# Head pairs in the K/Q transposes and two far blocks per score group in a block-sparse attention layer

## The chip, the cores and the metric

The kernel runs on the 8 cores of one Trainium2 chip (two dies of four cores). All cores run the same program on their own data; nothing is exchanged. The time is that of the slowest core in device microseconds. The profile is one execution, shown for the slowest core, number 4.

## What is computed

The reference is one layer of a hybrid decoder over x of shape (2, 8192, 1024). What matters here is the projection and the attention (the pooling branch, the merge and the feed-forward part are left out):

```python
h = rms_norm(x, norm1_g) * (1 + scale1) + shift1
q, k, v, p, g_attn, g_pool = split(h @ w_in)        # q, k, v: 8 heads x 64
q = rms_norm(heads(q), q_norm_g); k = rms_norm(heads(k), k_norm_g)
# attention over blocks of 256 keys: each query sees its own block causally, and of
# the blocks before it the 3 with the largest q . mean(k of the block)
gate = where(past, einsum('bhsd,bhnd->bhsn', q, k_mean), -inf)
_, sel = top_k(gate, 3)
logits = q . k / 8 + rel_bias[t5_bucket(distance)]   # selected blocks and own block
attn = softmax(logits) @ v
```

The relative bias is one constant beyond a distance of 128, so it cancels in the softmax for every block but a query's own and the one before it ("near" blocks). Those two get a table added; all earlier ones ("far" blocks) do not.

## The kernel before

Each core owns 2048 queries of one batch element and works on a window of 8192 keys that ends with them (tokens before the sequence are masked). It goes through five phases, each closed by `P.emit()`, behind which all engines meet. Phase 0 makes the modulation vectors. Phase 1 (stageA, stageB, stageC in lines 491 to 589) takes 64 tiles of 128 tokens. stageA normalises a tile and transposes it in bf16. stageB multiplies it by the K and V weights, and for the last 17 tiles also by those of Q and of the pooling input, sixteen matmuls of 512 columns for two outputs; headnorm normalises K (and Q) per head into `knp` and `qnp`, which are f32 here. stageC of the tile before transposes each of the 8 heads by itself, f32, 128x64 to 64x128 (lines 551 to 553, and 565 to 567 for Q), and adds the tokens of each head up with eight f32 one-column matmuls (lines 554 to 556), from which the block means of K come. ScalarE copies the 64x1024 result to `Kst` or `Qst` with the norm gain as scale, and every four tiles a transfer on SP's queue stores it in device memory (KS, QS). For every four Q tiles, sixteen gate tiles of eight matmuls follow.

Phase 2 (lines 606 to 712) goes through the 8 heads. Per head it loads K, V and Q; then for 17 query tiles a mask is built: a matmul of Q with the K means, six small VectorE operations that pick the three best blocks, an f32 transpose through TensorE (line 662) and a copy of 32x128 by ScalarE into rows 64 to 95 of `Qaug` (line 663). The mask thus enters the scores as 32 more rows of the contraction, against a one-hot of the block in `Kaug`. All 17 copies carry one key, so the scores of a head wait for the last of them. Then 9 chunks of queries follow (one of 128, eight of 256). For chunk ci with own block b = 23 + ci, all blocks 0 to b are taken; far blocks are 0 to b - 2. `S_of(n)` (line 676) issues two score matmuls of a block into one of three PSUM banks; the scores of block n + 1 are issued ahead of the exp of block n. Far blocks go straight through exp on ScalarE (line 701); near ones first get the table added on VectorE (line 697), into one of two buffers `tmpS`. Two matmuls (line 704) then add the block's values into an output bank, of which there are two. At a chunk's end VectorE copies the output, takes a reciprocal, an f32 matmul with `shiftm` moves it across partitions, and a product is stored.

The order on each engine is not that of the program. `Prog.schedule` (line 108) plans each phase ahead: of the next 48 operations of each engine it takes the one that can start first on planned durations, the earlier in the program if two are equal. A wait for another engine is planned as 0.35 us, one for the same engine as 0.1 us (also between two matmuls that write the same bank), a matmul of 256 columns as 0.141 us, and a change of TensorE's mode (rows, columns, f32 or not, transpose or not) as 0.4 us. A change of mode is a real wait in the program too: `emit` makes TensorE wait for its own last instruction (line 168).

Every matmul is recorded at helper line 329, every transpose at 333, activations at 337, copies at 361 or 363, transfers at 342 and two-operand VectorE operations at 345.

## Time and profile before

| | us |
|---|---|
| median of 3 runs | 3157.69 (3149.74 to 3157.78) |
| the profiled execution | 3154.41 |
| span of its slowest core | 3152.9 |
| TensorE matmul busy in it | 2574.7 (82%) |
| ScalarE busy | 1750.4 (56%) |
| VectorE busy | 1136.1 (36%) |

"Busy" is the time in which an engine has an instruction in work. Matmuls are pipelined: one of 256 columns is recorded as some 0.27 us long while the next starts 0.11 us after it, so distances between starts tell more than durations. The clock in a row is the share of TensorE's full clock that was granted; it has two levels, 1.2 and 2.4 GHz. A row of the timeline merges instructions of the same kind that follow each other: its first number is the start of the first, its second the time from there to the end of the last.

### The profile page before, as it was taken

The page shows a single profiled execution, that of the slowest core. Times are in us where ns is not written, and L with a number is a line of the kernel's source. Part 1 is how long each engine was busy: PE and PEld are TensorE (multiplying, and loading weights), DVE is VectorE, ACT ScalarE, POOL GpSimd, SP SyncE. Part 2 cuts the span into 40 slices and gives each one's busy share as a digit, 9 for nine tenths or more (in the row PEclk, how much of TensorE's full clock was granted, in tenths as well). Part 3 has the DMA queues.
Part 4 walks back from the last instruction along what each step waited for, and adds up shares of the span by engine and source line. Part 5 has one row for each costly group of instructions (what it writes and reads, how often), then busy time and mean ns, then how long its engine had stood idle before and what let it go on. Part 6 is the DMA issues. An engine that isn't in the chain of part 4 may idle for free. (4 is left out here: it accounts for less than half of the span.)

```text
span 3152.9 us, 51499 instructions; the slowest of 8 cores (3129.9 to 3152.9 us)
## 1 busy us (share of the span) xinstructions
PE 2574.7 (82%) x16231; PEld 1422.3 (45%) x16344; DVE 1136.1 (36%) x2108; ACT 1750.4 (56%) x3272; POOL 166.2 (5%) x127
## 2 busy tenths in 40 slices
PE   7689998988669797979797979796566667999499
PEld 3345555444335454545454545454322223444144
DVE  0346563222042323232323232322133324888411
ACT  0256665554259696969696969696121115777300
POOL 0000000000000000000000000000001111111022
PEclk9879898999779898989898989898577778999799
DMA  9854342221320101010101000002322213343523
GB/s 292 200 128 121 102 121 63 74 74 47 102 73 1 32 1 32 1 32 1 31 2 31 1 18 1 1 1 42 63 72 80 81 47 52 38 38 37 93 94 107
DMA packets 131684, 191.50 MB, mean 61 GB/s; under 512 B 56480, under 2 KB 101920, under 8 KB 127520
## 3 DMA queue, kind: packets, MB, share of 16 engines
q1 hardware_dynamic: 75376, 158.18, 17.0%
q0 software_dynamic: 56048, 30.02, 7.7%
q8 instruction: 143, 2.34, 0.3%
q14 instruction: 117, 0.96, 0.1%
HBM read 172.97 MB, written 45.22 MB: 69 GB/s over the span
## 5 line engine op out<-in xcount | busy, mean ns | idle before, releaser
L329 PE MATMUL psum<-arena 128*128 128x512 bf16 (+7 forms) x14799 | 2360.0, 307 | 419.7 <-ACT arena L337 54.8
L329 PEld LDWEIGHTS psum<-arena 128*128 128x128 bf16 (+4 forms) x14912 | 1278.8, 105 | 1513.2 <-issue 838.4
L337 ACT ACTIVATE arena<-psum 128x512 bf16<-128x512 f32 (+3 forms) x2033 | 1014.7, 573 | 127.5 <-PE psum L329 118.1
L345 DVE TENSOR_TENSOR arena<-psum,arena 128x256 f32<-128x256 f32 (+3 forms) x663 | 288.9, 453 | 1355.8 <-PE psum L329 1171.0
L337 ACT ACTIVATE arena<-arena 128x512 bf16<-128x512 f32 (+6 forms) x455 | 347.9, 778 | 353.6 <-DVE arena L345 272.8
L356 DVE SCALAR_TENSOR_TENSOR arena<-arena 128x2048 f32<-128x2048 f32 (+2 forms) x179 | 320.4, 1790 | 90.9 <-ACT arena L337 76.7
L333 PE MATMUL psum<-arena 128*128 128x128 bf16 (+2 forms) x1432 | 214.7, 294 | 151.2 <-DVE arena L345 78.1
L361 ACT COPY arena<-psum 128x512 f32<-128x512 f32 (+1 forms) x258 | 185.1, 719 | 154.5 <-PE psum L333 87.3
L333 PEld LDWEIGHTS psum<-arena 128*128 128x128 bf16 (+2 forms) x1432 | 143.5, 123 | 209.6 <-issue 206.6
L361 ACT CAST arena<-psum 32x128 bf16<-32x128 f32 (+1 forms) x234 | 91.6, 392 | 254.8 <-PE psum L333 152.5
L345 DVE TENSOR_TENSOR arena<-arena 128x1024 bf16<-128x1024 f32 (+2 forms) x120 | 170.5, 1421 | 93.7 <-PE psum L333 78.4
L369 DVE RECIPROCAL arena<-arena 128x1 f32<-128x1 f32 (+3 forms) x234 | 148.9, 638 | 150.8 <-ACT arena L337 143.4
L337 ACT ACTIVATE arena<-psum,arena 64x1024 bf16<-64x1024 f32 (+2 forms) x193 | 125.5, 650 | 130.6 <-PE psum L329 67.4
L345 POOL TENSOR_TENSOR arena<-arena 128x512 bf16<-128x512 f32 (+2 forms) x56 | 81.5, 1456 | 498.4 <-DVE arena L345 498.4
L510 DVE TENSOR_REDUCE arena<-arena 128x8 f32<-128x512 f32 x81 | 55.3, 683 | 132.5 <-ACT arena L337 132.2
L363 POOL COPY arena<-arena 128x4096 bf16<-128x4096 bf16 x8 | 28.8, 3602 | 976.3 <-PE psum L329 945.9
L349 DVE TENSOR_SCALAR arena<-arena 128x1 f32<-128x1 f32 (+1 forms) x272 | 58.2, 216 | 32.3 <-DVE arena L349 18.7
L337 ACT ACT_TABLE_LOAD x14 | 18.0, 1283 | 92.0 <-DMA arena<-xw 70.4
L342 POOL DMA_DIRECT2D arena<-wup x44 | 38.6, 878 | 304.9 <-PE psum L329 173.0
L363 DVE COPY arena<-psum 128x256 f32<-128x256 f32 (+1 forms) x72 | 29.5, 410 | 56.7 <-PE psum L329 56.7
L366 POOL MEMSET arena<- 128x4096 bf16 (+1 forms) x3 | 7.2, 2410 | 715.1 <-POOLq L224 714.8
L345 DVE TENSOR_TENSOR arena<-arena,psum 64x256 bf16<-64x256 f32 (+2 forms) x73 | 29.0, 397 | 31.1 <-PE psum L329 29.9
(20 smaller groups left out, 88.8 us busy)
## 6 DMA issues: line engine op xcount, KB each, us to landing
arena<-xw SPq DMA_DIRECT2D x81, 512.0 KB, 4.2
arena<-ada_w SPq DMA_DIRECT2D x16, 1536.0 KB, 8.7
arena<-wup POOLq DMA_DIRECT2D x44, 256.0 KB, 4.4
X1S<-arena SPq DMA_DIRECT2D x17, 512.0 KB, 2.9
VS<-arena SPq DMA_DIRECT2D x16, 512.0 KB, 4.7
KS<-arena SPq DMA_DIRECT2D x16, 512.0 KB, 4.3
SGS<-arena SPq DMA_DIRECT2D x8, 1024.0 KB, 4.5
arena<-KS SPq DMA_DIRECT2D x8, 1024.0 KB, 8.6
```

What stands on the lines that cost most here:

```text
L329: P.op('tensor', lambda e: e.matmul(out, lhsT=lhsT, rhs=rhs, start=start, stop=stop), R, W, dur=d, mode=(rk(lhsT.shape[0]), rk(fs(lhsT)), ...
L333: P.op('tensor', lambda e: e.transpose(out, in_, ident), R, W, dur=0.11, mode=(rk(in_.shape[0]), rk(fs(in_)), in_.dtype == F32, True))
L337: P.op('scalar', lambda e: e.activation(out=out, in_=in_, func=func, **kw), R, W, dur=edur('scalar', fs(in_)) + (0.1 if 'accum_out' in kw ...
L342: P.op(q, lambda e: e.dma_start(out=out, in_=in_), R, W, dma=sem, dur=2.0 + nb / 120000.0)
L345: P.op(eng, lambda e: e.tensor_tensor(out=out, in0=in0, in1=in1, op=op), R, W, dur=edur(eng, fs(out)))
L349: P.op(eng, lambda e: e.tensor_scalar(out=out, in0=in0, scalar1=s1, scalar2=None, op0=op0), R, W, dur=edur(eng, fs(out)))
L356: P.op('vector', lambda e: e.scalar_tensor_tensor(out=out, in0=in0, scalar=scalar, in1=in1, op0=op0, op1=op1), R, W, dur=edur('vector', fs ...
L361: P.op('scalar', lambda e: e.copy(out, in_), R, W, dur=edur(eng, fs(out)))
L363: P.op(eng, lambda e: e.tensor_copy(out, in_), R, W, dur=edur(eng, fs(out)))
L366: P.op(eng, lambda e: e.memset(ap, val), (), W, dur=edur(eng, fs(ap)))
L369: P.op('vector', lambda e: e.reciprocal(out, in_), R, W, dur=0.08 + 8 * fs(out) / 900.0)
L510: P.op('vector', lambda e: e.tensor_reduce(out=sm, in_=sq.rearrange("p (h d) -> p h d", d=64), axis=AX.X, op=ALU.add), ['sq'], [smk])
```

## The change

In phase 1 `knp` and `qnp` become bf16, and two heads are transposed at once, 128x128, four transposes for K into one bank and four for Q into another. The sums over tokens become four bf16 matmuls of 128 rows. `Kst` and `Qst` are 128 x 4 x 512 instead of 64 x 8 x 512. Since the K means of odd heads then lie in partitions 64 to 127, two transfers from SBUF to SBUF on SP's queue bring them to `kmeanT`. In phase 2 the far blocks go in groups of two: four score matmuls into two banks, one exp over both, four value matmuls; the near two blocks form one group with one `tmpS`. There are two such pairs of banks and three `PT` buffers, and `S_of` with its call one block ahead is gone. The mask copy goes to VectorE. The core of the diff:

```diff
-        knp = [T1([512], F32) for _ in range(2)]
-        qnp = [T1([512], F32) for _ in range(2)]
-        Kst = [T1([8, 512], BF16, parts=64) for _ in range(2)]
+        knp = [T1([512], BF16) for _ in range(2)]
+        qnp = [T1([512], BF16) for _ in range(2)]
+        Kst = [T1([4, 512], BF16) for _ in range(2)]
...
-            for h in range(8):
-                TR(psum[0:64, 4 * 512 + h * 128: 4 * 512 + (h + 1) * 128], knp[s][:, h * 64:(h + 1) * 64], ident_f,
-                   [('knp', s), 'ident_f'], [('ps', 4 + h // 4)])
-            for h in range(8):
-                MM(psum[0:64, 6 * 512 + h * 64 + wt: 6 * 512 + h * 64 + wt + 1], knp[s][:, h * 64:(h + 1) * 64],
-                   onesf[:, 0:1], True, True, [('knp', s), 'onesf'], [('ps', 6)])
+            for hp in range(4):
+                TR(bank16(4)[:, hp * 128:(hp + 1) * 128], knp[s][:, hp * 128:(hp + 1) * 128], ident_bf,
+                   [('knp', s), 'ident_bf'], [('ps', 4)])
+            for hp in range(4):
+                MM(psum[:, 6 * 512 + hp * 64 + wt: 6 * 512 + hp * 64 + wt + 1], knp[s][:, hp * 128:(hp + 1) * 128],
+                   onesb[:, 0:1], True, True, [('knp', s), 'onesb'], [('ps', 6)])
...
-        ACT(kmeanT[0:64], kms, AF.Copy, ['kms', 'gk256'], ['kmeanT'], scale=gk256[0:64])
+        ACT(kmp, kms, AF.Copy, ['kms', 'gk256'], ['kmp'], scale=gk256)
+        kmT4 = kmeanT[0:64].rearrange("p (hp two) b -> p hp two b", two=2)
+        DMA('sync', kmT4[:, :, 0, :], kmp[0:64], ['kmp'], [('kmeanT', 0)], 'kmt')
+        DMA('sync', kmT4[:, :, 1, :], kmp[64:128], ['kmp'], [('kmeanT', 1)], 'kmt')
...
-        PT = [T2([2, 256], BF16) for _ in range(4)]
-        tmpS = [T2([2, 256], F32) for _ in range(2)]
+        PT = [T2([4, 256], BF16) for _ in range(3)]
+        tmpS = T2([4, 256], F32)
...
-                CP('scalar', Qaug[hbuf][64:96, ti * 128:(ti + 1) * 128],
-                   psum[64:96, 6 * 512: 6 * 512 + 128], [('ps', 6)], [('Qmask', hbuf)])
+                CP('vector', Qaug[hbuf][64:96, ti * 128:(ti + 1) * 128],
+                   psum[64:96, 7 * 512: 7 * 512 + 128], [('ps', 7)], [('Qmask', hbuf)])
...
+                far = list(range(0, b - 1))
+                groups = [far[i:i + 2] for i in range(0, len(far), 2)] + [[b - 1, b]]
+                for gi, grp in enumerate(groups):
+                    sp = srr[0] % 2
                     srr[0] += 1
...
+                    sv = psum[:, sp * 1024:(sp + 1) * 1024].rearrange("p (k q) -> p k q", q=256)
+                    skeys = [('ps', 2 * sp + i) for i in range(len(grp))]
+                    for i, n in enumerate(grp):
+                        for ktl in range(2):
+                            kt_ = 2 * n + ktl
+                            MM(sv[:, 2 * i + ktl, 0:nq], Kaug[hbuf][0:96, kt_ * 128:(kt_ + 1) * 128],
+                               Qaug[hbuf][0:96, qc0:qc0 + nq], True, True,
+                               Kk + [('Qaug', hbuf), ('Qmask', hbuf)], [('ps', 2 * sp + i)])
...
+                    if gi == len(groups) - 1:
+                        for i, n in enumerate(grp):
+                            for ktl in range(2):
+                                j0 = q0 + (128 if n == b else 384) - 128 * ktl
+                                TT('vector', tmpS[:, 2 * i + ktl, 0:nq], sv[:, 2 * i + ktl, 0:nq],
+                                   Ttab[:, h, j0:j0 + nq], ALU.add, [('ps', 2 * sp + i), 'Ttab'], ['tmpS'])
+                        ACT(PT[pi][:, 0:nk, 0:nq], tmpS[:, 0:nk, 0:nq], AF.Exp, ['tmpS'], [('PT', pi)])
+                    else:
+                        ACT(PT[pi][:, 0:nk, 0:nq], sv[:, 0:nk, 0:nq], AF.Exp, skeys, [('PT', pi)])
+                    for i, n in enumerate(grp):
                         for ktl in range(2):
...
+                            kt_ = 2 * n + ktl
+                            MM(Ops, Vaug[hbuf][:, kt_, :], PT[pi][:, 2 * i + ktl, 0:nq], (n == 0 and ktl == 0),
+                               (n == b and ktl == 1), [('Vaug', hbuf), ('Vaug1', hbuf), ('PT', pi)], [('ps', ob)])
```

## Rows read from the trace of the kernel before

**Rows 1.** The page's slices: busy tenths in 40 equal parts of the span.

```profile
PE   7689998988669797979797979796566667999499
PEclk9879898999779898989898989898577778999799
```

**Rows 2.** Busy time by stretch: PE, PEld, DVE, ACT, POOL, then clock, DMA share, GB/s.

```profile
216.00:486.00 270.00, 249.67 (x1821) 154.50 (x1840) 160.09 (x232) 180.38 (x308) 0.00 (x0) 0.92 0.41 112
486.00:842.00 356.00, 314.62 (x1858) 170.49 (x1882) 87.29 (x141) 170.34 (x281) 0.00 (x0) 0.94 0.21 59
...
1105.00:1200.00 95.00, 90.45 (x695) 56.57 (x696) 23.67 (x39) 86.77 (x173) 0.00 (x0) 1.00 0.01 2
...
1203.00:1229.00 26.00, 12.21 (x42) 4.93 (x42) 18.86 (x109) 5.63 (x19) 3.60 (x1) 0.61 0.36 92
```

**Rows 3.** Groups by shape, 216 to 486 us: count, busy us, mean ns, idle before.

```profile
L333 PE MATMUL psum<-arena 128*64 128x128 f32 x304 | 46.3, 304 | 5.7 <-ACT arena L337 0.2
...
L329 PE MATMUL psum<-arena 128*64 128x1 f32 x616 | 39.0, 197 | 3.0
...
L333 PE MATMUL psum<-arena 128*128 128x128 bf16 x304 | 27.8, 265 | 2.8
```

**Rows 4.** Timeline of TensorE, 400 to 418 us: start, us, instructions.

```profile
400.79 1.04 PE L333 MATMUL psum<-arena 128*64 128x128 f32 x8
401.97 2.00 PE L329 MATMUL psum<-arena 128*64 128x1 f32 x32
...
405.30 1.05 PE L333 MATMUL psum<-arena 128*128 128x128 bf16 x16
406.72 7.03 PE L329 MATMUL psum<-arena 128*128 128x512 bf16 x31 [0.36 <-PE psum L333]
413.90 1.03 PE L333 MATMUL psum<-arena 128*64 128x128 f32 x8
```

**Rows 5.** Timeline of TensorE, 668 to 680 us, in a Q tile.

```profile
674.01 1.79 PE L333 MATMUL psum<-arena 128*64 128x128 f32 x16 [0.25 <-PE psum L329]
678.16 2.10 PE L329 MATMUL psum<-arena 128*128 128x512 bf16 x9 [2.36 <-ACT arena L337]
```

**Rows 6.** Timeline of ScalarE, 1184 to 1205 us: a chunk of thirty far blocks.

```profile
1186.24 0.58 ACT L337 ACTIVATE arena<-psum 128x512 bf16<-128x512 f32 x1
1186.71 0.62 ACT L337 ACTIVATE arena<-arena 128x512 bf16<-128x512 f32 x1
...
1188.27 14.08 ACT L337 ACTIVATE arena<-psum 128x512 bf16<-128x512 f32 x28 [0.45 <-PE psum L329]
...
1204.28 0.63 ACT L337 ACTIVATE arena<-arena 128x512 bf16<-128x512 f32 x1 [0.28 <-DVE arena L345]
```

**Rows 7.** Timelines of ScalarE and TensorE in windows of 0.02 us near 1141 us.

```profile
1140.45 1.11 ACT L337 ACTIVATE arena<-psum 128x512 bf16<-128x512 f32 x2
...
1141.03 0.43 PE L329 MATMUL psum<-arena 96*128 96x256 bf16 x2
...
1141.29 0.50 PE L329 MATMUL psum<-arena 96*128 96x256 bf16 x3
...
1141.46 0.59 ACT L337 ACTIVATE arena<-psum 128x512 bf16<-128x512 f32 x1
```

**Rows 8.** Groups by shape over the whole span: ScalarE by number of columns.

```profile
L337 ACT ACTIVATE arena<-psum 128x512 bf16<-128x512 f32 x1760 | 901.4, 594 | 85.0 <-PE psum L329 83.0 <-remote 1.8
...
L337 ACT ACTIVATE arena<-psum,arena 64x1024 bf16<-64x1024 f32 x81 | 89.7, 1107 | 59.6 <-PE psum L333 59.2
...
L337 ACT ACTIVATE arena<-psum 128x256 bf16<-128x256 f32 x176 | 61.5, 384 | 17.0 <-PE psum L329 12.2
```

**Rows 9.** Timeline of VectorE, 1201.9 to 1206 us: the adds of the near blocks.

```profile
1202.27 1.81 DVE L345 TENSOR_TENSOR arena<-psum,arena 128x256 f32<-128x256 f32 x4 [11.87 <-PE psum L329]
```

**Rows 10.** Groups by shape over the whole span: the mask copy, and a copy on VectorE.

```profile
L361 ACT CAST arena<-psum 32x128 bf16<-32x128 f32 x136 | 35.0, 257 | 156.8 <-PE psum L333 152.5 <-PE psum L329 4.3
...
L363 DVE COPY arena<-psum 128x128 f32<-128x128 f32 x8 | 2.3, 292 | 11.3 <-PE psum L329 11.3
```

More of the change, by code:

```diff
@@ L421, in build_nc @@
         MEMSET('vector', onesf, 1.0, ['onesf'])
+        onesb = G([2], BF16)
+        MEMSET('vector', onesb, 1.0, ['onesb'])
         epsb = G([1], F32)
@@ L472, in build_nc @@
         xw_v = xw.rearrange("(t p) c -> t p c", p=128)
-        KS_v = KS.rearrange("h d t -> d h t")
-        QS_v = QS.rearrange("h d t -> d h t")
+        KS_v = KS.rearrange("(hp two) d t -> (two d) hp t", two=2)
+        QS_v = QS.rearrange("(hp two) d t -> (two d) hp t", two=2)
         VS_v = VS.rearrange("h p x -> p h x")
@@ L564, in stageC @@
             if ti >= 0:
-                for h in range(8):
-                    TR(psum[0:64, 4 * 512 + h * 128: 4 * 512 + (h + 1) * 128], qnp[s][:, h * 64:(h + 1) * 64], ident_f,
-                       [('qnp', s), 'ident_f'], [('ps', 4 + h // 4)])
+                for hp in range(4):
+                    TR(bank16(5)[:, hp * 128:(hp + 1) * 128], qnp[s][:, hp * 128:(hp + 1) * 128], ident_bf,
+                       [('qnp', s), 'ident_bf'], [('ps', 5)])
                 tl = 0 if ti == 0 else (ti - 1) % 4
                 ACT(Qst[:, :, tl * 128:(tl + 1) * 128],
-                    psum[0:64, 4 * 512: 6 * 512].rearrange("p (h t) -> p h t", t=128), AF.Copy,
-                    [('ps', 4), ('ps', 5), 'gqcol'], ['Qst'], scale=gqcol[0:64])
+                    bank16(5, 512).rearrange("p (h t) -> p h t", t=128), AF.Copy,
+                    [('ps', 5), 'gqcol'], ['Qst'], scale=gqcol)
                 if ti == 0 or tl == 3:
@@ L598, in build_nc @@
         stageC(63)
-        kms = T1([8, 32], F32, parts=64)
-        ksv = psum[0:64, 6 * 512: 7 * 512].rearrange("p (h b two) -> p h b two", h=8, two=2)
+        kms = T1([4, 32], F32)
+        kmp = T1([4, 32], BF16)
+        ksv = psum[:, 6 * 512: 6 * 512 + 256].rearrange("p (h b two) -> p h b two", h=4, two=2)
         CP('scalar', kms, ksv[:, :, :, 0], [('ps', 6)], ['kms'])
         TT('vector', kms, kms, ksv[:, :, :, 1], ALU.add, ['kms', ('ps', 6)], ['kms'])
-        ACT(kmeanT[0:64], kms, AF.Copy, ['kms', 'gk256'], ['kmeanT'], scale=gk256[0:64])
+        ACT(kmp, kms, AF.Copy, ['kms', 'gk256'], ['kmp'], scale=gk256)
+        kmT4 = kmeanT[0:64].rearrange("p (hp two) b -> p hp two b", two=2)
+        DMA('sync', kmT4[:, :, 0, :], kmp[0:64], ['kmp'], [('kmeanT', 0)], 'kmt')
+        DMA('sync', kmT4[:, :, 1, :], kmp[64:128], ['kmp'], [('kmeanT', 1)], 'kmt')
         P.emit()
@@ L671, in build_nc @@
                 orr[0] += 1
[L672 removed]
+                ob = 4 + oi
                 Ops = bank(ob, nq)
                 Kk = [('Kaug', hbuf), ('Kaug1h', hbuf)]
[L676 to L677 removed]
+                far = list(range(0, b - 1))
+                groups = [far[i:i + 2] for i in range(0, len(far), 2)] + [[b - 1, b]]
+                for gi, grp in enumerate(groups):
+                    sp = srr[0] % 2
                     srr[0] += 1
[L679 to L684 removed]
```

60 lines of the change are left out of this document (18 added, 42 removed).

## Prediction

> **What bounds the kernel now.** I read the slices first: sixteen of the forty alternate between a PE digit of 9 and one of 6 or 7, one pair for each of the 8 heads, and the clock line follows them [rows 1]. Two stages are touched, so I then read the windows of each [rows 2]. In the projection stage (216 to 842 us) TensorE is busy 250 of 270 us and 315 of 356 us, at a granted clock of 0.92 and 0.94, with ScalarE at 180 of 270: TensorE bounds it. In the far blocks of attention (1105 to 1200 us) TensorE shows 90 of 95 us and ScalarE 87 of 95, so neither alone is proved to be the bound; the hand-overs decide that. The mask stretch of a head (1203 to 1229 us) has TensorE at 12, ScalarE at 6 and VectorE at 19 of 26 us: a chain through VectorE, at clock 0.61.
>
> The hand-overs of one far block are legible one by one [rows 7]. An exp starts at 1140.45 and takes 0.594, so it ends at 1141.04; the value matmul that needs it starts at 1141.19 (the second of two from 1141.03, ending 1141.46, 0.27 long): 0.15 us. From there matmuls follow 0.11 apart; the score matmul that refills the freed bank is the last of the three from 1141.29, so it starts at 1141.52 and ends at 1141.79. The exp that reads it starts at 1141.95 (the one before starts at 1141.46 [rows 7], and they lie 0.49 apart): 0.15 to 0.16 us. Exp 0.594, hand-over 0.15, three matmul steps 0.33, the last matmul 0.27, hand-over 0.15: 1.50 us until a bank is used again. There are three score banks, so 0.50 us per block, and 28 exps in a row take 14.08 us, (14.08 - 0.59)/27 = 0.4995 [rows 6]. The bound there is this **loop through the score banks**; ScalarE alone would do a block in 0.47, which is what two exps with their data ready lie apart (1186.24 and 1186.71 [rows 6]), and TensorE in 4 x 0.11 = 0.44.
>
> **The projection stage: what is removed.** One period of two tiles [rows 4]: main matmuls until 400.6, eight f32 transposes 1.04 us, 32 half-steps of the sixteen f32 one-column matmuls 2.00, eight f32 transposes more, as long, sixteen bf16 transposes 1.05, then the next main run at 406.72, and the next period at 413.90: 13.1 us. The change replaces sixteen f32 transposes by eight bf16 ones (spacing (1.05 - 0.22)/15 = 0.055 us) and sixteen f32 column matmuls by eight bf16 ones, which also share the mode of the main matmuls. No bf16 one-column matmul is in the trace; its weights are 128 columns, so I take 0.06 us, the f32 half-step (39.0/616 [rows 3]), with 0.03 and 0.11 as ends (half of it, and a far matmul's step). Removed: 1.04 + 2.00 + 1.04 and three hand-overs of about 0.15 between modes, 4.5 us. Added: 8 x 0.055 + 8 x 0.06 = 0.9. That is 3.6 us per two tiles, 1.8 per tile. The sums over 38 tiles (304 f32 transposes, eight to a tile) say the same: 46.3 + 39.0 us go, 152 transposes at 27.8/304 = 0.091 and 152 matmuls at 0.06 come, 62 us or 1.64 per tile [rows 3]. Not all of it will stay: that work also covered waits. At 674 to 678 us, where the f32 work has run out, TensorE waits 2.36 us for ScalarE's copy of the transposed tile [rows 5]. ScalarE works 180/38 = 4.7 us per tile and loses 0.5 (its K copy shrinks from 64x1024 at 1.11 us to 128x512 at 0.59 plus the scale operand [rows 8]), VectorE 4.2 [rows 2], against 5.3 left to TensorE. I take 1.35 per tile, between 0.9 and 1.8. About 42 of the 47 K-only tiles are limited by TensorE (the first ones wait for weights): 57 us. The 17 tiles that also carry Q lose a second group of f32 transposes: 2 x 1.19 + 1.2 removed, 8 x 0.055 + 0.25 added, 2.9 us; I keep 2.5: 43 us. **Gain 100 us**, between 60 and 130.
>
> The K means now leave by two small transfers that wait for each other on one semaphore. They stand on SP's queue behind the K store and ahead of the next stage's loads; the last sixteen gate tiles of matmuls run beside them, so I cost them at nothing, and at up to 5 us if the planner puts the sums last. K and Q stores move the same bytes in the same 1 KB pieces: nothing. The bf16 outputs of the head norm cost VectorE nothing that a row shows.
>
> **Attention: three slots become two.** A group is two far blocks: four score matmuls, one exp of 1024 columns, four value matmuls, and there are two slots of two banks. The explicit look-ahead is gone, so the order is what the planner makes of it. It takes whatever is ready first, and the earlier line in a tie. When exp(g) ends, both the values of g and the scores of g+2 become ready at the same planned moment; the values stand earlier. Its rule that a matmul into the same bank is ready 0.1 after the last one makes it alternate: value, score, value, score, and so on. So the **last score matmul is the eighth** of the batch, as it is the fourth of four before. The exp of 1024 columns has no row: 256 columns take 0.38 and 512 take 0.59 [rows 8], so two more steps of 0.21 give 1.01; the upper end is the 64x1024 row, 1.11. The loop is then 1.01 + 0.15 + 7 x 0.11 + 0.27 + 0.15 = 2.36 us for two slots, **1.18 us per pair against 1.00 now**. ScalarE needs 2 x 0.47 - 0.05 = 0.9 per pair (a start to start of 0.47 less two column steps of 0.21 is 0.05 of fixed cost, saved once) and TensorE 0.9, so neither sets it; the saved fixed cost falls into a wait.
>
> Per head, chunks 1 to 8 have 23 to 30 far blocks, 212 in all. Before, a chunk with 30 takes from 1186.71 to 1204.28, 17.6 us [rows 6], that is 30 x 0.4995 + 2.6; eight chunks give 105.9 + 20.8 = 127 us. After, 108 groups x 1.18 = 127.4, of which four are single blocks (0.5 us less each), and the near group: four adds of VectorE, which took 1.81 us with two buffers [rows 9] and about 2.1 with one, sit in one slot's loop while the other slot goes on; following the starts through a chunk end gives 1.2 + 0.6 us for it. 127.4 - 2 + 8 x 1.8 = 140 us. **Loss 13 us per head, 105 in all**; between 30 (0.03 less per pair and a near group that hides wholly) and 185 (exp at 1.11, and the near exp ahead of the next chunk's first). Chunk 0 has 128 columns at the low clock and is limited by TensorE's eight matmuls either way: +3 us in all.
>
> The mask copy moves from ScalarE, which had 0.26 us for it and idled, to VectorE, which is the chain: 17 per head, in 26 us [rows 2, 10]. No row has this copy on VectorE; 128x128 takes 0.29 [rows 10], part of it in the gaps where VectorE waits for itself. I take 0.2 each, 3.4 per head, **27 us in all**, between -14 (a ScalarE hand-over less) and 48. Behind it queue the next tile's mask steps, and for those waits the first scores of the head.
>
> Sum: -100 + 105 + 3 + 27 = +35 on the profiled execution's 3154.4 us, **3190 us**. That execution lies 0.1% under the median of the runs, 3157.7. About 0.3%, 9.5 us, is what a measurement of this kernel can tell from no change.
>
> **The rivals.** *The projection gain outweighs the loop.* TensorE keeps its whole 1.8 and 2.9 us per tile (42 x 1.78 + 17 x 2.9 = 124) and attention loses only some 75, with masks free: 3105 us. For it: 20 us of TensorE idle [rows 2] that also shrink. Against: the 2.36 us wait. Deciding point: a K tile under 5.4 us. Chance 0.20.
> *The scores go first in each batch*, because the planner frees a slot before it plans the values. Then the last score is the fourth: 1.01 + 0.15 + 0.33 + 0.27 + 0.15 = 1.91, 0.96 per pair, limited by ScalarE nearly. Attention gains 0.04 x 108 x 8 = 35 us and masks cost 27: with the near parts 3040 to 3060 us. Chance 0.12; the alternating order [rows 7] speaks against it.
> *The clock falls in attention*, since TensorE would stream only 8 x 0.11 of 1.18 us. At 1.2 GHz the steps double, the loop is near 3.2, 1.6 per pair; for half of the time that adds 0.21 x 864 = 180 us: 3370. Now the granted clock is 1.00 there, 0.61 where TensorE is busy 12 of 26 us [rows 2]; 75% is nearer to the former. Chance 0.06. The Trainium skill (TensorE: Matmul & The Clock Gate, "A second HAM failure mode: psum-queue depth-cycling") describes just this, short idles between matmul groups that cycle through banks letting the clock toggle; by that rule the time would be this rival's, and the trace shows no such toggling so far, with an idle in every block.
>
> **How the numbers follow.** The forecast, a loss in attention that exceeds the projection gain, has 0.57 with 3140 to 3265 as its own range; the rivals 0.20, 0.12 and 0.06; 0.05 for anything else. The range 3090 to 3270 leaves out the score-first case and the clock case. Faster by over 0.3%: 0.20 + 0.12 and little of the forecast's own lower end, 0.34. Within 0.3%: 0.10. Slower: 0.56.
>
> **What would show it.** In the changed profile: K tiles about 5.75 us apart instead of 270/38 = 7.1, with ScalarE or VectorE as what TensorE waits for; exps of 128x1024 about 1.01 us long, whose starts average 1.18 apart with ScalarE idle between; eight matmuls in a row, value and score in turn; a clock of 1.00 there; heads some 17 us longer; masks 0.2 us further apart. Starts under 1.0 apart, or K tiles under 5.4, would make the forecast wrong.

## The result and the profile after

The kernel with the change takes 3241.6 us (median of 8 runs, 3236.8 to 3259.0), against 3155.1 for the kernel before in its 8 runs beside it: a ratio of 1.028, with an interval of 1.026 to 1.030. It is 86 us slower. The forecast was 3190, 32 to 35 us slower. The profiled execution took 3240.02 us; the rows of after below are of core 1, whose span is 3238.4. Executions in which one die ran at a lower clock than the other are left out of all times, and where such a one was profiled, the rows are of a core of the other die.

The ends of the phases, on core 4 before and core 1 after, split the difference. Phase 0 ends at 101.5 us before and at 107.0 after (+5.5), the projection takes 746.4 and then 627.5 us (**-119**), attention 1337.8 and then 1537.5 (**+200**), the rest 966.8 and 966.0. Cores differ: over the eight of each execution phase 0 ends at 100.6 to 103.4 us before and at 101.9 to 107.0 after, and the projection takes 742.8 and 628.3 us in the median, 114.5 less. So both halves of the prediction have their sign; the projection is 14 to 19 us beyond its term, within its bounds, and attention lost 65 us more than the 135 it was given.

The slices of the page, as in [rows 1]. The deep alternation of 9 and 6 is gone: attention is now at 8 and 6, so TensorE has waits in the far blocks too.

```profile
PE   6668889893877868686786868678457666999599
PEclk9889999995989979898997979899577668999799
```

The windows, with the columns of [rows 2]: K tiles, Q tiles, far blocks with chunk ends, and the mask stretch of a head.

```profile
230.00:430.00 200.00, 170.41 (x1135) 82.39 (x1136) 140.62 (x215) 145.26 (x285) 0.00 (x0) 0.97 0.47 147
440.00:734.00 294.00, 255.78 (x1426) 123.42 (x1424) 77.78 (x127) 149.39 (x266) 0.00 (x0) 0.96 0.22 71
812.00:950.00 138.00, 112.14 (x875) 78.23 (x874) 31.81 (x59) 106.05 (x110) 0.00 (x0) 1.00 0.00 1
957.00:984.00 27.00, 11.42 (x39) 4.90 (x39) 18.37 (x103) 0.63 (x2) 2.09 (x1) 0.50 0.17 49
```

In the far blocks TensorE went from 90 of 95 us [rows 2] to 112 of 138 (81%), ScalarE from 87 of 95 to 106 of 138 (77%). Neither is the bound: both wait for each other in turn, at a granted clock of 1.00.

**Projection.** TensorE's timeline over one period of two K tiles, which answers to [rows 4], and then two groups by shape of the window 372 to 432 us, which answer to [rows 3]:

```profile
395.27 1.17 PE L333 MATMUL psum<-arena 128*128 128x128 bf16 x18
397.17 0.49 PE L333 MATMUL psum<-arena 128*128 128x128 bf16 x6 [0.73 <-ACT arena L337]
397.91 1.77 PE L329 MATMUL psum<-arena 128*128 128x512 bf16 x11 [0.24 <-DVE arena L369]
400.11 5.88 PE L329 MATMUL psum<-arena 128*128 128x512 bf16 x29 [0.43 <-ACT arena L361]
406.14 1.17 PE L333 MATMUL psum<-arena 128*128 128x128 bf16 x18
```

```profile
L333 PE MATMUL psum<-arena 128*128 128x128 bf16 x132 | 9.1, 218 | 4.9 <-ACT arena L337 4.0
L329 PE MATMUL psum<-arena 128*128 128x1 bf16 x42 | 6.9, 165 | 0.0
```

The f32 stretches of 1.04 + 2.00 + 1.04 us are gone. The one-column matmuls have no stretch of their own any more: they share the mode of the 512-column ones and lie between them. What has come instead is the waits of 0.73, 0.24 and 0.43 us for ScalarE and VectorE.

**Attention.** ScalarE's timeline from 830 us on, which answers to [rows 6, 7]; a name `arena<-arena` marks the near exp, two of which stand here:

```profile
830.61 1.94 ACT L337 ACTIVATE arena<-psum 128x1024 bf16<-128x1024 f32 x2 [0.94 <-PE psum L329]
832.99 1.94 ACT L337 ACTIVATE arena<-psum 128x1024 bf16<-128x1024 f32 x2 [0.43 <-PE psum L329]
835.36 1.94 ACT L337 ACTIVATE arena<-psum 128x1024 bf16<-128x1024 f32 x2 [0.43 <-PE psum L329]
838.64 1.03 ACT L337 ACTIVATE arena<-psum 128x1024 bf16<-128x1024 f32 x1 [1.35 <-PE psum L329]
839.57 1.05 ACT L337 ACTIVATE arena<-arena 128x1024 bf16<-128x1024 f32 x1
840.51 2.02 ACT L337 ACTIVATE arena<-psum 128x1024 bf16<-128x1024 f32 x2
842.82 2.08 ACT L337 ACTIVATE arena<-psum 128x1024 bf16<-128x1024 f32 x2 [0.29 <-PE psum L329]
845.19 1.02 ACT L337 ACTIVATE arena<-psum 128x1024 bf16<-128x1024 f32 x1 [0.29 <-PE psum L329]
847.16 1.94 ACT L337 ACTIVATE arena<-psum 128x1024 bf16<-128x1024 f32 x2 [0.94 <-PE psum L329]
...
856.87 1.06 ACT L337 ACTIVATE arena<-arena 128x1024 bf16<-128x1024 f32 x1 [0.21 <-DVE arena L345]
```

TensorE's and VectorE's rows around that chunk's end:

```profile
834.15 1.97 PE L329 MATMUL psum<-arena 128*128 128x256 bf16 x16 [0.41 <-ACT arena L337]
836.53 2.26 PE L329 MATMUL psum<-arena 128*128 128x256 bf16 x18 [0.41 <-ACT arena L337]
839.47 1.89 PE L329 MATMUL psum<-arena 96*128 96x256 bf16 x14 [0.68 <-DVE arena L345]
...
843.99 1.05 PE L329 MATMUL psum<-arena 128*128 128x256 bf16 x8 [0.26 <-ACT arena L337]
845.19 0.62 PE L329 MATMUL psum<-arena 128*64 128x256 f32 x2
845.96 1.94 PE L329 MATMUL psum<-arena 128*128 128x256 bf16 x16
...
837.31 2.01 DVE L345 TENSOR_TENSOR arena<-psum,arena 128x256 f32<-128x256 f32 x4 [7.53 <-ACT arena L337]
841.46 0.42 DVE L363 COPY arena<-psum 128x256 f32<-128x256 f32 x1 [2.14 <-PE psum L329]
841.99 1.75 DVE L369 RECIPROCAL arena<-arena 64x256 f32<-64x256 f32 x1
```

In a far stretch two exps come every 2.37 us (832.99, 835.36), **1.19 per group of two blocks** where the old loop needs 1.00 [rows 6]. A batch of sixteen matmuls takes 1.97 and is value and score in turn; then TensorE waits 0.41 for the next exp, and ScalarE 0.43 for the batch. At the chunk's end there are three more losses. The near scores finish in the batch from 836.53 and the adds run from 837.31 to 839.32; between 837.30 and 839.57, where the near exp starts, ScalarE runs one exp, the following chunk's first, after 1.35 us of idle instead of 0.43. The slot of the near group can be refilled only after the adds (the scores from 839.47). And the f32 matmul of the division, at 845.19, costs a change of mode on either side, for which the exp at 847.16 waits 0.94 instead of 0.43.

The mask stretch is 29.36 us of idle ScalarE, and the copy is now in VectorE's chain. First ScalarE at a head's end, then VectorE over one mask (start to start 1.40 us):

```profile
952.95 1.06 ACT L337 ACTIVATE arena<-arena 128x1024 bf16<-128x1024 f32 x1 [1.61 <-DVE arena L660]
983.37 1.09 ACT L337 ACTIVATE arena<-psum 128x512 bf16<-128x512 f32 x2 [29.36 <-PE psum L329]
...
970.18 0.20 DVE L660 MAX8 arena<-arena 128x8 f32<-128x32 f32 x1
970.40 0.29 DVE L363 CAST arena<-psum 32x128 bf16<-32x128 f32 x1
...
971.58 0.19 DVE L660 MAX8 arena<-arena 128x8 f32<-128x32 f32 x1
```

Three groups by shape over the whole span, which answer to [rows 8, 10]: the exp of 1024 columns, the K and Q copy, the mask copy.

```profile
L337 ACT ACTIVATE arena<-psum 128x1024 bf16<-128x1024 f32 x832 | 823.3, 1022 | 250.2 <-PE psum L329 248.2 <-ACT arena L337 0.3
...
L337 ACT ACTIVATE arena<-psum,arena 128x512 bf16<-128x512 bf16 x81 | 53.9, 690 | 5.3 <-PE psum L333 4.6
...
L363 DVE CAST arena<-psum 32x128 bf16<-32x128 f32 x136 | 39.3, 289 | 14.7 <-PE psum L333 10.6 <-PE psum L329 0.3
```

The exp is 1.02 us where 1.01 was worked out, and waits 250 us for TensorE in all; the copy of a transposed tile is 0.69, 0.10 over the 0.59 to which the prediction added a scale operand without a size; the mask copy is 0.29.

To compare kernels I cut a head in three by the starts of exps: chunk 0 (first exp to its near exp), chunks 1 to 8 (that near exp to the one of chunk 8), and the boundary (from there to the next head's first exp, 952.95 to 983.37 above). These are means over the heads of one core, in us. The last column is the median of the runs, with their number. The sets were measured one after another; the kernel before took 3153.5 to 3159.8 us beside them, and 3191.0 beside the set of no adds, near exp cut in two, mask on ScalarE and the first combination, so differences of a few us between sets rest on the stretches and not on the times.

| kernel | chunk 0 | chunks 1 to 8 | boundary | time |
|---|---|---|---|---|
| before | 10.45 | 126.9 | 25.8 | 3155.1 (8) |
| after | 10.2 | 147.5 | 30.2 | 3241.6 (8) |
| projection alone | 10.4 | 126.9 | 26.4 | 3045.0 (2) |
| attention alone | 10.1 | 147.3 | 30.4 | 3355.5 (3) |
| scores ahead | 10.2 | 128.9 | 30.5 | 3092.2 (3) |
| no adds | 8.5 | 140.9 | 29.7 | 3167.8 (6) |
| no division | 10.2 | 143.9 | 26.5 | 3182.7 (3) |
| neither | 8.4 | 137.9 | 27.2 | 3123.4 (9) |
| near exp cut in two | 9.7 | 144.8 | 29.5 | 3214.7 (7) |
| shift in bf16 | 10.3 | 144.2 | 31.2 | 3227.7 (2) |
| near exp later | 10.6 | 145.2 | 30.1 | 3225.1 (3) |
| mask on ScalarE | 10.2 | 147.4 | 26.1 | 3202.7 (2) |
| scores ahead, mask, cut | 9.5 | 127.1 | 28.3 | 3053.9 (3) |
| scores ahead, mask, bf16 | 10.2 | 126.1 | 27.2 | 3051.0 (3) |
| all four | 9.55 | 124.2 | 26.1 | 3013.5 (2) |
| projection, bf16 shift | 10.5 | 123.8 | 26.8 | 3023.6 (4) |

The 108 groups of far blocks in chunks 1 to 8 of after, at 1.186 and less 0.5 for each of four single blocks, are 126.1 us; before, 212 blocks at 0.4995 are 105.9. What is left, eight chunk ends (near blocks, output, division), is 147.5 - 126.1 = 21.4 or **2.68 us each, against 2.62 before**.

### The profile page after: what moved, and what is told of

Its sections match the earlier page's. It is cut to its first block and busy times, and to the rows that moved or that the text cites. A ratio compares the mean times of both kernels' runs of the same rounds, so it can differ in the third digit from the quotient of the medians.

```text
span 3238.4 us, 45167 instructions; the slowest of 8 cores (3226.3 to 3238.4 us)
## 1 busy us (share of the span) xinstructions
PE 2450.6 (76%) x15252; PEld 1373.0 (42%) x15252; DVE 1172.7 (36%) x2245; ACT 1639.9 (51%) x2148; POOL 166.0 (5%) x127
## 5 line engine op out<-in xcount | busy, mean ns | idle before, releaser
L329 PE MATMUL psum<-arena 96*128 96x256 bf16 (+9 forms) x14144 | 2317.5, 315 | 577.2 <-ACT arena L337 186.3
L337 ACT ACTIVATE arena<-psum 128x1024 bf16<-128x1024 f32 (+3 forms) x1113 | 981.3, 910 | 572.3 <-PE psum L329 563.2
L345 DVE TENSOR_TENSOR arena<-psum,arena 128x256 f32<-128x256 f32 (+4 forms) x663 | 295.3, 455 | 1252.5 <-PE psum L329 1023.1
L337 ACT ACTIVATE arena<-arena 128x1024 bf16<-128x1024 f32 (+4 forms) x383 | 334.9, 891 | 310.2 <-DVE arena L345 236.4
L333 PE MATMUL psum<-arena 128*128 128x128 bf16 (+1 forms) x1108 | 133.1, 251 | 203.5 <-DVE arena L345 84.7
L333 PEld LDWEIGHTS psum<-arena 128*128 128x128 bf16 (+1 forms) x1108 | 81.0, 108 | 255.5 <-issue 255.0
L337 ACT ACTIVATE arena<-psum,arena 128x512 bf16<-128x512 bf16 (+2 forms) x193 | 89.9, 476 | 75.3 <-PE psum L329 66.3
L361 ACT CAST arena<-psum 128x512 bf16<-128x512 f32 x98 | 57.2, 585 | 66.9 <-PE psum L329 66.1
L363 DVE COPY arena<-psum 128x256 f32<-128x256 f32 (+1 forms) x72 | 29.5, 410 | 139.3 <-PE psum L329 139.3
L349 DVE TENSOR_SCALAR arena<-arena 128x32 f32<-128x32 f32 (+1 forms) x272 | 48.4, 208 | 9.6 <-DVE arena L660 0.3
L363 DVE CAST arena<-psum 32x128 bf16<-32x128 f32 x136 | 39.3, 289 | 14.7 <-PE psum L333 10.6
```

What stands on the lines that cost most here:

```text
L329: P.op('tensor', lambda e: e.matmul(out, lhsT=lhsT, rhs=rhs, start=start, stop=stop), R, W, dur=d, mode=(rk(lhsT.shape[0]), rk(fs(lhsT)), ...
L333: P.op('tensor', lambda e: e.transpose(out, in_, ident), R, W, dur=0.11, mode=(rk(in_.shape[0]), rk(fs(in_)), in_.dtype == F32, True))
L337: P.op('scalar', lambda e: e.activation(out=out, in_=in_, func=func, **kw), R, W, dur=edur('scalar', fs(in_)) + (0.1 if 'accum_out' in kw ...
L345: P.op(eng, lambda e: e.tensor_tensor(out=out, in0=in0, in1=in1, op=op), R, W, dur=edur(eng, fs(out)))
L349: P.op(eng, lambda e: e.tensor_scalar(out=out, in0=in0, scalar1=s1, scalar2=None, op0=op0), R, W, dur=edur(eng, fs(out)))
L361: P.op('scalar', lambda e: e.copy(out, in_), R, W, dur=edur(eng, fs(out)))
```

## The experiments

### The two halves

Projection alone is the change's part up to line 609, with phase 2 of before; attention alone is the reverse.

```diff
-        knp = [T1([512], F32) for _ in range(2)]
+        knp = [T1([512], BF16) for _ in range(2)]
...
+        DMA('sync', kmT4[:, :, 0, :], kmp[0:64], ['kmp'], [('kmeanT', 0)], 'kmt')
```

> The projection part of the change alone (bf16 head pairs, transposes of two heads, bf16 sums, the two small transfers of the K means); attention as in the kernel before, with three score banks and the mask copy on ScalarE. If the two parts add up, as I hold, the projection stage ends 119 us earlier, as it does in the changed kernel (627.5 us long there against 746.4), and the time is 3155 - 119 = 3036 us. The forecast had 3055 (a gain of 100). Rival: part of that gain is only seen because the changed attention starts differently (loads of the first head behind the small transfers, a colder TensorE); then the time is above 3060.

```diff
-                for n in range(b + 1):
...
+                groups = [far[i:i + 2] for i in range(0, len(far), 2)] + [[b - 1, b]]
```

> The attention part alone (groups of two far blocks, two slots, one buffer for the near adds, mask copy on VectorE) behind the unchanged f32 projection. If the parts add up: 3155 + 198 = 3353 us, with 24.7 us more per head, of which 20.6 lie in chunks 1 to 8 and 4.5 between heads. The forecast had 3290 (105 + 27 + 3 more). If the parts help each other, it is below 3330.

Measured 3045.0 and 3355.5: -110 and +200 from 3155.1. Together that gives 3245, and after is 3241.6: the halves add. The projection alone is 9 us above the 3036 expected, and under the rival's 3060; the 119 behind the 3036 is the difference of two slowest cores, and the medians over cores, 114.5 apart, come nearer to the 110. The old loop runs unchanged behind the new projection: 25 exps in a row in 12.58 us, (12.58 - 0.59)/24 = 0.50.

```profile
877.68 12.58 ACT L337 ACTIVATE arena<-psum 128x512 bf16<-128x512 f32 x25 [0.43 <-PE psum L329]
```

### The order in the loop

```diff
+            scores(items[0])
+            scores(items[1])
...
+                if ix + 2 < len(items):
+                    scores(items[ix + 2])
                 for i, n in enumerate(grp):
                     for ktl in range(2):
```

All groups of a head are listed first; `scores` holds the four score matmuls of a group, and stands ahead of the value matmuls.

> The changed kernel with one thing moved: the scores of the group two ahead are issued after a group's exp and ahead of its values (across chunk ends too), so the planner, which breaks ties by program order, puts the four score matmuls first in each batch. Same groups, same two slots, same exps of 1024 columns. By the loop: 1.02 + 0.15 + 3 x 0.11 + 0.27 + 0.15 = 1.93 us for two slots, 0.96 per pair instead of 1.19; 864 pairs x 0.22 = 190 us less, 3240 - 190 = 3050 us, with ScalarE busy over 90% in the far blocks. Rival: two slots instead of three, or wide exps, cost by themselves whatever the order; then it stays at 3240, within 20 us.

Measured 3092.2, 149 us under after. ScalarE's timeline on core 7 (span 3091.6), one far stretch, and then a few instructions of it, from windows of at most 0.01 us:

```profile
868.96 6.00 ACT L337 ACTIVATE arena<-psum 128x1024 bf16<-128x1024 f32 x6 [0.77 <-PE psum L329]
875.46 5.57 ACT L337 ACTIVATE arena<-psum 128x1024 bf16<-128x1024 f32 x6 [0.50 <-PE psum L329]
```

```profile
869.88 1.02 ACT L337 ACTIVATE arena<-psum 128x1024 bf16<-128x1024 f32 x1
871.04 0.27 PE L329 MATMUL psum<-arena 96*128 96x256 bf16 x1
871.60 0.49 PE L329 MATMUL psum<-arena 96*128 96x256 bf16 x3
872.02 1.02 ACT L337 ACTIVATE arena<-psum 128x1024 bf16<-128x1024 f32 x1
873.51 0.38 PE L329 MATMUL psum<-arena 96*128 96x256 bf16 x2
873.94 1.02 ACT L337 ACTIVATE arena<-psum 128x1024 bf16<-128x1024 f32 x1
```

The place of the last score in the batch sets the loop, and this run shows it at two places. A matmul of 96 rows is a score. The planner did not put all four scores first in every batch. In two of three (192 of the 312 inside chunks on this core) the order is score, value, score, score, value, score, value, value: the batch from 871.04 has its last score sixth, at 871.60 with two values behind it, and the slot's next exp starts 2.14 us after its last one (869.88 to 872.02). In nearly all others the scores come first (873.19 to 873.51), and it is 1.92 us (872.02 to 873.94). The working of the loop gives 1.02 + 0.15 + 5 x 0.11 + 0.27 + 0.15 = 2.14 and, with 3 x 0.11, 1.92. That settles the mechanism. The mean is (2.14 + 2.14 + 1.92)/6 = 1.03 per group, instead of 1.19; the row of six exps in 6.00 us leaves out the stop of 0.50 behind it, and most such stops are 0.2 us long. The expectation had 0.96 with the scores first in all batches, so 42 us of its gain are missing: 0.07 x 108 x 8 = 60 by the loop, less 17 by chunk ends that cost 2.4 us and not 2.68 (128.9 less 108 x 1.03 - 2, over eight).

### What a chunk's end is made of

Without the adds (the near scores go straight through the exp):

```diff
-                        ACT(PT[pi][:, 0:nk, 0:nq], tmpS[:, 0:nk, 0:nq], AF.Exp, ['tmpS'], [('PT', pi)])
-                    else:
-                        ACT(PT[pi][:, 0:nk, 0:nq], sv[:, 0:nk, 0:nq], AF.Exp, skeys, [('PT', pi)])
+                    ACT(PT[pi][:, 0:nk, 0:nq], sv[:, 0:nk, 0:nq], AF.Exp, skeys, [('PT', pi)])
```

> The kernel after without the table added to the near blocks: their scores go straight through the exp like a far group's, and the four VectorE adds of each chunk are left out (the bias and the causal cut of a query's own block are missing from the output). It prices the near group, which the prediction had at 1.8 us per chunk (1.2 us over a group that does not wait, and 0.6 for the rest of the chunk's end). In the kernel after, a chunk takes 1.186 us per far group and some 2.5 us more. Theory A (the near group is the mis-sized term: its adds of 2.0 us and the exp behind them lie in one slot's loop, and the other slot can run once meanwhile and then stands still, because its next exp is queued behind the near exp): the 2.5 falls to one more group, 1.19, and what is left of the shift matmul's two changes of mode, 0.3 to 0.4. Chunks 1 to 8 of a head go from 147.5 to 137 to 140 us, and the time from 3241 to 3165 to 3185. Theory B (the other slot does go on, as the prediction had it, and the missing time is the chunk's own end, output copy and shift): the adds cost 0.6 us per chunk, chunks 1 to 8 stay at 142 to 143 and the time is 3200 to 3210.

The time, 3167.8, is in the range of theory A, and chunks 1 to 8 at 140.9 lie between the two. The adds cost (147.5 - 140.9)/8 = 0.82 us per chunk. ScalarE's rows on core 2 show the regular loop going on, without the 1.35, but with a 0.94 in each chunk:

```profile
843.57 1.94 ACT L337 ACTIVATE arena<-psum 128x1024 bf16<-128x1024 f32 x2 [0.43 <-PE psum L329]
846.45 1.94 ACT L337 ACTIVATE arena<-psum 128x1024 bf16<-128x1024 f32 x2 [0.94 <-PE psum L329]
848.83 1.94 ACT L337 ACTIVATE arena<-psum 128x1024 bf16<-128x1024 f32 x2 [0.43 <-PE psum L329]
```

Without the division:

```diff
-                RECIP(Osb[oi][64:128, 0:nq], Osb[oi][64:128, 0:nq], [('Osb', oi)], [('Osb', oi)])
...
-                MM(shp, shiftm, Osb[oi][:, 0:nq], True, True, [('Osb', oi), 'shiftm'], [('ps', 7)])
...
+                CP('vector', attnT[0:64, h, qc0:qc0 + nq], Osb[oi][0:64, 0:nq], [('Osb', oi)], [('attnT', h)])
```

> The kernel after without the division at a chunk's end: reciprocal, shift matmul in f32 and product are left out, VectorE only copies the output out of its bank and once more into place, so the output is not divided by the sum of the weights. Without the adds, chunks 1 to 8 of a head took 140.9 us; 116 groups at 1.186, less 0.5 for each of four single blocks, are 135.6, so 5.3 us or 0.66 per chunk are left that no group explains. Theory A (that is the shift matmul: two changes of mode, each with a wait of TensorE for itself, in the middle of a following far group): chunks 1 to 8 fall from 147.5 to 141.5 to 143 us, and the time from 3241 to 3185 to 3200, as each head boundary also loses 1 or 2 us. Theory B (it is the change of the output bank or the order at the end of a chunk, with or without a shift): no more than the 3.2 us that a bf16 shift matmul gave, chunks 1 to 8 at 144 or above and the time at 3210 or above.

Chunks 1 to 8 at 143.9 are at the edge of theory B: the division is 3.6 us per head there, 0.45 per chunk, and not the whole 0.66. The time, 3182.7, lies below both, because the boundary lost 3.7 us: at a head's end, reciprocal (1.75 us), shift and product stand between the last output and most of the next head's masks on VectorE (955.99 to 959.60 us in after). With both taken away:

> The kernel after without the four adds of the near group and without the division at a chunk's end (the table is not added and the output not divided). Chunks 1 to 8 of a head took 147.5 us with both, 140.9 without the adds, 143.9 without the division. If a chunk's end is made of a group, the adds and the division, side by side, they come to 137.3 with both gone; far groups alone would be 116 x 1.186 - 2 = 135.6. Theory A (parts add): 136.5 to 138, and the time 3120 to 3150, as the boundary loses some 4 us as well. Theory B (both are ways of waiting at the same place, so one hides the other): 139 to 141.

137.9 us and 3123.4: adds and division add up, but for 0.6 us per head (147.5 - 6.6 - 3.6 = 137.3), and don't hide each other. What is left, (137.9 - 126.1)/8 = 1.48, is the near group as an ordinary group (1.19) and 0.29 that stays unexplained.

The shift matmul alone in bf16, in the mode of its neighbours:

```diff
-                MM(shp, shiftm, Osb[oi][:, 0:nq], True, True, [('Osb', oi), 'shiftm'], [('ps', 7)])
+                MM(psum[:, 7 * 512: 7 * 512 + nq], shiftb, Rb[oi][:, 0:nq], True, True, [('Rb', oi), 'shiftb'], [('ps', 7)])
```

> The changed kernel with the matmul that shifts the reciprocal across partitions at each chunk's end made bf16 and 128x128, the mode of the score and value matmuls (VectorE copies the reciprocal to bf16 first), so TensorE has no change of mode in the far loop. In the changed kernel this matmul holds a batch back by about 0.9 us (845.2 to 846.0 us of the trace). If that is the term that was left out of the forecast, 64 chunks x 0.9 = 58 us go: 3183 us, and chunks 1 to 8 of a head take 140 us instead of 147. Rival: what was left out is the near group itself, whose four adds go one by one through one buffer; then the time stays above 3225.

3227.7 (3223.3 and 3232.0): the theory that this one matmul is the whole of the missing time falls. It is worth 0.4 us per chunk (147.5 to 144.2), nearly all that the division costs inside the chunks; the boundary is 1.0 us longer, with a further copy on VectorE.

The near exp cut in two, the first half under the second pair of adds:

```diff
-                        ACT(PT[pi][:, 0:nk, 0:nq], tmpS[:, 0:nk, 0:nq], AF.Exp, ['tmpS'], [('PT', pi)])
+                            ACT(PT[pi][:, 2 * i:2 * i + 2, 0:nq], tmpS[:, 2 * i:2 * i + 2, 0:nq], AF.Exp,
+                                [('tmpS', i)], [('PT%d' % pi, i)])
```

> The kernel after with the near group's exp of 1024 columns cut in two of 512, one per block, each behind its own two adds (two halves of the buffer that no longer wait for each other). It undoes the near part of the grouping alone. Theory A (adds and exp in one slot's loop set the end of a chunk): the first exp runs under the second pair of adds and the chain ends with an exp of 0.6 instead of 1.0 us; 0.4 us per chunk from that and up to 0.2 from adds 0.45 instead of 0.5 apart, so chunks 1 to 8 fall from 147.5 to 142.5 to 144.5 us and the time to 3200 to 3215. Theory B (the near exp's place in the slot is hidden by the other slot): no change, within 8 us of 3241.

3214.7, at the upper end of theory A: 0.34 us per chunk (147.5 to 144.8, just above its 144.5), and 0.7 at each boundary, where nothing follows that could hide the chain.

The order of the near exp alone, by one planned duration:

```diff
                                    Ttab[:, h, j0:j0 + nq], ALU.add, [('ps', 2 * sp + i), 'Ttab'], ['tmpS'])
+                        P.ops[-1].dur += 0.3
```

> The kernel after with one planned duration changed and no work: the last add of the near group is planned 0.3 us longer, so that the planned length of the four adds (4 x 0.364 and three waits of 0.1, 1.76 us) comes near the 2.01 us measured. With that the planner puts the near exp behind the following chunk's first far exp at all chunk ends that have a following chunk; in the kernel after it does so at six of eight, and puts it ahead at the ends of chunks 0 and 4. Chunk 5, whose start that is, and the interval into it: a regular end costs some 2.45 us over its far groups, the one of chunk 4 costs 3.17. Theory A (the order costs that difference): chunks 1 to 8 of a head fall from 147.5 to 146.6 to 147.0, and the time by 4 to 8 us. Theory B (the order decides more, since it also shifts which slot the next chunk begins in): 3 us per head or more, the time at 3217 or below. Theory C: no gain, since the wait only moves to the next exp.

3225.1, 16 us under after; a head is 2.0 us shorter (187.9 to 185.9). That is between A and B: the planner thinks the adds shorter than they are and so, at the ends of chunks 0 and 4, puts the near exp in front of an exp whose data are ready, and ScalarE stands still behind it. Over the nine chunks of a head that is 0.2 us each (2.3 won in chunks 1 to 8, 0.4 lost in chunk 0).

### The mask copy

```diff
-                CP('vector', Qaug[hbuf][64:96, ti * 128:(ti + 1) * 128],
+                CP('scalar', Qaug[hbuf][64:96, ti * 128:(ti + 1) * 128],
```

> The kernel after with one step undone: the mask copy is ScalarE's again instead of VectorE's. Theory A (the copy stands in VectorE's chain at 0.26 us a mask): the masks go from 1.40 back to some 1.15 us apart, the head boundary from 30.2 to 25.8 us as in the kernel before, 4.4 us per head, and the time falls by 35 us to 3206. Theory B (the copy on VectorE costs only what the prediction took, 0.2 us a mask, and the rest of the boundary's growth comes from the last near group of the head, which has no following chunk to hide it): the boundary falls to 26.8 to 27.2 and the time by 25 to 28 us, to 3215.

3202.7, and the boundary goes from 30.2 to 26.1: theory A, 4.1 us per head. The masks' transposes, which the change also moved into the bank of the shift, stay there in this run; with all else that is new at a boundary they come to the 0.3 left to the 25.8 of before. On VectorE (core 3) one mask now follows the last at 1.13 us, with no copy between:

```profile
965.90 0.20 DVE L660 MAX8 arena<-arena 128x8 f32<-128x32 f32 x1
...
967.03 0.20 DVE L660 MAX8 arena<-arena 128x8 f32<-128x32 f32 x1
```

### A version that beats both

Three combinations (scores ahead, mask and cut; scores ahead, mask and bf16 shift; all four), and the old loop with the bf16 shift. Where the near exp is cut in a combination, each add also has a key of its own, so that the four do not wait for each other:

> All remedies in one: the kernel after with the scores of the next group but one ahead of the values, the mask copy on ScalarE and the near exp cut in two. With the scores ahead alone the time was 3092. If the parts add as priced (mask 25 to 35, near exp 0.4 to 0.6 us for 64 chunks, 25 to 40), it comes to 3020 to 3040, under the projection change alone (3045), so that a grouped attention loop can be worth having. Rival: with the scores ahead the loop through the slots is no longer what waits, ScalarE is, and two exps of 512 cost it a second fixed part; then the split gives nothing or less, and the time is 3055 to 3070, over the projection change alone.

> The kernel after with scores ahead of the values, mask copy on ScalarE and the shift matmul in bf16 (the reciprocal is rounded to bf16 for it). Scores ahead alone gave 3092; the mask copy gave 33 (4.1 us per head); the shift in bf16 gave 3.2 us per head in chunks 1 to 8 and took 1.0 back at the boundary. Theory A (parts add): 3035 to 3045, level with the projection change alone at 3045. Theory B (with the scores ahead the change of mode is hidden by the look-ahead): 3055 to 3062.

> The same with the near exp cut in two as well. Scores ahead, mask copy and cut near exp together gave 3054, with chunks 1 to 8 at 127.1 us and a boundary of 28.3. Theory A: the shift in bf16 takes 2 to 3.2 us per head, 3028 to 3040, below the projection change alone. Theory B: it takes nothing, since two far groups are in flight when the mode changes: 3050 to 3056.

> The projection of the kernel after with the attention of the kernel before, and the shift matmul in bf16. It asks whether the f32 shift costs the old loop anything. Theory A (in the kernel before the planner puts the shift beside the near adds, where ScalarE waits for VectorE anyway, so its changes of mode are hidden): within 8 us of the 3045 of the projection change alone. Theory B (the change of mode costs the old loop what it costs the new one, some 3 us per head): 3018 to 3028, which would be the fastest kernel of all.

With scores ahead and the mask on ScalarE, cutting the near exp gave 3053.9 (nearer to the rival) and the bf16 shift 3051.0 (between its theories), both short of the projection alone (3045.0). With both it is **3013.5**, 140 us under the 3153.5 that the kernel before took beside it; these are two runs, 3013.2 and 3013.9. The bf16 shift takes 40 us here, more than theory A gave it: 2.9 us per head in chunks 1 to 8 and 2.2 at the boundary, which it had made longer by itself. The projection with the old loop and the bf16 shift is at 3023.6 (3020.5 to 3032.6; ratio to before 0.959, 0.957 to 0.962). Theory B holds there: the change of mode costs the old loop 3.1 us per head too (126.9 to 123.8). So the grouped loop, with all four remedies, is worth some 10 us more than the ungrouped one with the bf16 shift; that is two runs against four, and hardly more than the 0.3% which the prediction takes as the least that a measurement can tell. ScalarE in the kernel with all four, core 1:

```profile
874.15 0.63 ACT L337 ACTIVATE arena<-arena 128x512 bf16<-128x512 f32 x1 [1.28 <-PE psum L329]
874.69 1.00 ACT L337 ACTIVATE arena<-psum 128x1024 bf16<-128x1024 f32 x1
875.60 0.62 ACT L337 ACTIVATE arena<-arena 128x512 bf16<-128x512 f32 x1
876.11 2.88 ACT L337 ACTIVATE arena<-psum 128x1024 bf16<-128x1024 f32 x3
879.17 6.02 ACT L337 ACTIVATE arena<-psum 128x1024 bf16<-128x1024 f32 x6 [0.18 <-PE psum L329]
```

Its two near exps lie on either side of the next chunk's first, and between far exps no wait in these rows is longer than 0.18 us.

## Why the prediction was right in sign and wrong in size

- **The bound and its loop: right.** The loop through the score slots was worked out as 1.18 us per group, with exps of 1.01; it is 1.19 with exps of 1.02, with value and score in turn and ScalarE idle between. Far blocks cost 126.1 - 105.9 = 20.2 us per head more; the prediction's own terms give 19.5. Moving the scores forward gave 2.14 and 1.92 us per two groups, each as the working has it for the place of the last score, so the cause is shown and not only argued.
- **The chunk's end: the step that failed.** The prediction let it fall from 2.6 us to 1.2 + 0.6 = 1.8, which is a gain of 6.4 us per head hidden in its "loss of 13". It fell not at all (2.68). 0.87 us by 64 chunks are 56 us, more than the whole gap of 52 between forecast and result; the other misses nearly cancel. Of the 0.87, 0.45 is the division, which is inside the 2.6 of before and has no part in the 1.8: a group and 0.6 for all the rest. The adds, 2.01 us long through one buffer (1.81 through two [rows 9]), cost 0.82 by themselves and so 0.2 more than that 0.6; the order of the near exp (0.2) is about that difference. Some 0.2 to 0.3 no run assigns. The sentence "sit in one slot's loop while the other slot goes on" is where it went wrong: the other slot does go on, but for one exp of 1.02 in the 2.27 us that the near group takes from 837.30 on, and the slot that the adds hold starts its next scores only at 839.47. My bound of 185 for attention named "the near exp ahead of the next chunk's first" and so held the loss of the chunks, 165.
- **The masks: a little small.** I took 0.2 us from a neighbouring copy; the copy takes 0.29 (its mean over 136 is 289 ns) and stretches a mask by 0.27. 4.1 to 4.4 per head instead of 3.4, 6 to 8 us in all.
- **The projection: 114 to 119 instead of 100.** The K tiles lie 5.55 us apart by their V copies (forecast 5.75; before, 7.08). From the first V copy to that of the first Q tile it is 356.2 us before and 279.8 after, a gain of 76 where I had 57; from there to the end of the stage 352.9 and 307.9, 45 where I had 43. By that tile's pooling copy, 0.5 us behind its V copy before and 9.7 us after, the two gains are 67 and 54, so the split between K and Q tiles is not sharp. I kept 1.35 of 1.8 per tile and 1.53 stayed; and a one-column matmul between two of 512 columns costs 0.03 us (it and the large one after it take 0.241 from start to start, the large one 0.215), the lower end of my bounds. The waits for ScalarE and VectorE that I had set the rest aside for are there: 0.73, 0.24 and 0.43 in the period above.
- **The rivals.** "The projection gain outweighs the loop" had its deciding point at a K tile under 5.4 us; 5.55 came near, and its projection of 124 and mine of 100 lie on either side of what was gained, but attention lost 200 and not 75. "Scores go first" didn't happen in this kernel, and is what the remedy builds on; even there the planner did it in one batch of three. "The clock falls" is refuted: the granted clock is 1.00 over 812 to 950 us, the level of 2.4 GHz, with TensorE busy 112 of 138 us and idle in every batch. The Trainium skill (TensorE: Matmul & The Clock Gate, "A second HAM failure mode: psum-queue depth-cycling") reports the clock toggling in a kernel of 512-column matmuls that idles shortly and often between groups which cycle through banks; this trace, with 256 columns, doesn't show it, at an idle of 0.41 us in every 2.37.
- **The K means' transfers** cost nothing that shows: with the new projection alone, attention takes 1341.8 us from the end of the projection to its own (736.0 to 2077.8), against 1337.8 before, and 3.8 of the 4.0 us lie at one boundary between heads, the fifth (29.4 where before has 25.6).

## What to carry to other kernels

Price a stage by its loop, through every engine and hand-over that one buffer passes, and then price what interrupts the loop by the same rule: read the cost of an interruption from the kernel before as one number, and let none of its parts go without naming the row that goes. Two slots of double size in place of three lost overlap here, most of which came back when the producer of the next slot was issued ahead of the consumer of this one. And an order that a planner makes from assumed durations is a part of the kernel: 0.25 us too little for four adds was worth 16 us.

## What the runs showed that I had not expected

- Grouping saved ScalarE next to nothing. With data ready, exps of 1024 columns start 0.92 us apart (1.94 for two, less 1.02), and two of 512 take 2 x 0.47 = 0.94 [rows 6]. The prediction had 0.90 and counted the saving as lost in a wait; there was hardly any.
- One f32 matmul of 256 columns among bf16 ones costs both loops some 0.4 us of ScalarE's time per chunk, though it is itself recorded at 0.62 for its two parts: the loop has no slack for two changes of mode (0.94 of waiting instead of 0.43).
- The planner did not keep the order that the program wrote. With the scores first the loop takes 1.03 us per group and not 0.96, a little more than two blocks of the old one (1.00), because two batches of three still have a value between the scores; a ScalarE that never waits would need 0.92. A loop with all batches in the written order was not run.
